# A 16-bit look-up of the chosen places with a tree of additions, and one gate product for eight tokens

### Which function is being tuned?

```python
def peer_layer(xn, w_pq, sub_keys, expert_u, expert_v):
    qp = (xt @ w_pq).reshape(t, PEER_HEADS, 2, PEER_QDIM // 2)
    scores = jnp.einsum('thpd,hpkd->thpk', qp, sub_keys).astype(jnp.float32)
    s_top, i_top = lax.top_k(scores, PEER_TOPK)
    cand = (s_top[:, :, 0, :, None] + s_top[:, :, 1, None, :]).reshape(t, PEER_HEADS, PEER_TOPK * PEER_TOPK)
    cand_idx = (i_top[:, :, 0, :, None] * PEER_NKEYS + i_top[:, :, 1, None, :]).reshape(t, PEER_HEADS, PEER_TOPK * PEER_TOPK)
    best, pos = lax.top_k(cand, PEER_TOPK)
    idx = jnp.take_along_axis(cand_idx, pos, axis=-1)
    gate = jax.nn.softmax(best, axis=-1).astype(xn.dtype)
    ...
        u = expert_u[ib]
        h = jax.nn.gelu(jnp.einsum('lkd,ld->lk', u, xb), approximate=False)
        return jnp.einsum('lk,lkd->ld', gb * h, expert_v[ib])
```

### What was edited?

The look-up's comparison and product work on 16-bit numbers (F16) in place of 32-bit ones, with the indices stored in pairs and a table of 16 x 16 numbers laid down once by ScalarE. Its sum over 16 candidates becomes a tree of four additions. The one-hot rows of eight tokens stand in one order for the step, so that the gates' product is one instruction of 2048 elements in place of two of 1024. The costs in `peer_order` are set anew, which moves the places of tiles and dot products in the list.

```diff
-            costs = [3.0] * 5 + [2.0] + [1.6] * 5 + [5.4, 4.4, 2.4, 4.4, 8.0]
-            one_step, one_dot, early = 1.65, 1.4, 92
+            costs = [3.0] * 5 + [2.4] + [1.6] * 5 + [4.8, 3.1, 1.4, 3.1, 8.0]
+            one_step, one_dot, early = 1.45, 1.4, 92
...
+                e.activation(self.iota_a, bc(c("iota")[:, 0:16].unsqueeze(2), [128, 16, 16]), ACT.Copy)
...
                 if i == 5:
                     w.wait_ge(*V.now())
-                    e.tensor_copy(self.F16, self.I16.rearrange("p g k -> p (g k)"))
+                    Iv = self.I16.rearrange("p (h s) k -> p s h k", s=2)
+                    for r in range(2):
+                        e.tensor_copy(self.F16[:, r], bc(Iv[:, r].unsqueeze(3), [128, 8, 16, 2]))
...
                 if i in (11, 13):
...
-                    e.tensor_tensor(self.EQ, bc(self.HF[r].rearrange("p (h k) -> p h k", h=8).unsqueeze(3), [128, 8, 16, 16]),
-                                    bc(it16.unsqueeze(1).unsqueeze(1), [128, 8, 16, 16]), ALU.is_equal).then_inc(V.sem, V.up())
+                    e.tensor_tensor(self.EQ, bc(self.AB[r].unsqueeze(2), [128, 8, 16, 16]),
+                                    bc(self.iota_a.unsqueeze(1), [128, 8, 16, 16]), ALU.is_equal).then_inc(V.sem, V.up())
                 if i in (12, 14):
...
-                    e.tensor_tensor(self.EQ, self.EQ, bc(Fv[:, :, r, :].unsqueeze(2), [128, 8, 16, 16]), ALU.mult).then_inc(
-                        V.sem, V.up())
+                    e.tensor_tensor(self.EQ.rearrange(pairs, d=2), self.EQ.rearrange(pairs, d=2),
+                                    bc(self.F16[:, r].rearrange("p h a d -> p (h a) d").unsqueeze(2), [128, 128, 8, 2]),
+                                    ALU.mult).then_inc(V.sem, V.up())
+                    for n in (8, 4, 2):
+                        w.wait_ge(*V.now())
+                        e.tensor_tensor(self.EQ[:, :, 0:n, :], self.EQ[:, :, 0:n, :], self.EQ[:, :, n:2 * n, :],
+                                        ALU.add).then_inc(V.sem, V.up())
...
-                    e.tensor_reduce(self.IX[r].rearrange("p (h k) -> p h k", h=8), self.EQ, AX.X, ALU.add).then_inc(
-                        V.sem, V.up())
+                    e.tensor_tensor(self.IX[r].rearrange("p (h k) -> p h k", h=8), self.EQ[:, :, 0, :], self.EQ[:, :, 1, :],
+                                    ALU.add).then_inc(V.sem, V.up())
...
-                e.tensor_scalar(a, A0, MAGIC, None, ALU.subtract).then_inc(V.sem, V.up())
+                e.tensor_scalar(a, A0, MAGIC, None, ALU.subtract)
+                e.tensor_scalar(self.AB[0].rearrange("p h k -> p (h k)"), A0, MAGIC, None, ALU.subtract).then_inc(V.sem, V.up())
...
-                for g in range(2):
-                    names = [(self.tag, "one_hot", i)] if g else []
-                    oh = OH[:, g, 1:2, :, :].rearrange("p x t (i d) -> p x t i d", d=2)
-                    e.tensor_tensor(GO[:, g, :, :, :].rearrange("p x t (i d) -> p x t i d", d=2), bc(oh, [128, 2, 4, 64, 2]),
-                                    bc(self.RG[:, 2 * i + g, :, :, :].unsqueeze(3), [128, 2, 4, 64, 2]), ALU.mult).then_inc(
-                                        V.sem, V.up(*names))
+                e.tensor_tensor(GO.rearrange("p x t (i d) -> p x t i d", d=2),
+                                bc(OH[:, 1:2, :, :].rearrange("p x t (i d) -> p x t i d", d=2), [128, 2, 8, 64, 2]),
+                                bc(self.RG[:, i, :, :, :].unsqueeze(3), [128, 2, 8, 64, 2]), ALU.mult).then_inc(
+                                    V.sem, V.up((self.tag, "one_hot", i)))
```

More of the change, by code:

```diff
@@ L1163, in __init__ @@
                 self.PD = [at_(o + 5120 + 128 * r, 128) for r in range(4)]
-                self.EQ = at_(o + 6144, 2048).rearrange("p (h a b) -> p h a b", h=8, a=16)
+                self.EQ = at_(o + 6144, 1024).bitcast(F16).rearrange("p (h a k) -> p h a k", h=8, a=16)
                 self.C2 = at_(o + 2048, 8 * PAIRS).rearrange("p (h n) -> p h n", h=8)
@@ L1168, in __init__ @@
                 self.I16 = at_(o + 256, 256).bitcast(U32).rearrange("p (g k) -> p g k", g=16)
-                self.F16 = at_(o + 512, 256)
+                self.F16 = at_(o + 512, 256).bitcast(F16).rearrange("p (s h a d) -> p s h a d", s=2, h=8, d=2)
+                self.iota_a = at_(o + 1024, 128).bitcast(F16).rearrange("p (a k) -> p a k", a=16)
+                self.AB = [at_(o + 1152 + 64 * r, 64).bitcast(F16).rearrange("p (h k) -> p h k", h=8) for r in range(2)]
                 self.BV = at_(o + 768, 128).rearrange("p (h k) -> p h k", h=8)
                 self.BP = at_(o + 896, 128).bitcast(U32).rearrange("p (h k) -> p h k", h=8)
-                self.HF = [at_(o + 1280 + 128 * r, 128) for r in range(2)]
+                self.HF = at_(o + 1280, 128)
                 self.IX = [at_(o + 1536 + 128 * r, 128) for r in range(2)]
@@ L1176, in __init__ @@
                 o += 2048
-                self.RT = at_(o, 768).bitcast(F16).rearrange("p (g r t d) -> p g r t d", r=2, t=4, d=2)
-                self.RG = at_(o + 768, 768).bitcast(F16).rearrange("p (g x t d) -> p g x t d", x=2, t=4, d=2)
+                self.RT = at_(o, 768).bitcast(F16).rearrange("p (g r t d) -> p g r t d", r=2, t=8, d=2)
+                self.RG = at_(o + 768, 768).bitcast(F16).rearrange("p (g x t d) -> p g x t d", x=2, t=8, d=2)
                 self.iota16 = at_(o - 64, 64).bitcast(F16)
@@ L1181, in __init__ @@
                 self.GS = [at_(4096 * r, 4096).rearrange("p (i t) -> p i t", t=32) for r in range(2)]
-                self.OH = [at_(10240 + 2048 * r, 1024).bitcast(F16).rearrange("p (g r t i) -> p g r t i", g=2, r=2, t=4)
+                self.OH = [at_(10240 + 2048 * r, 1024).bitcast(F16).rearrange("p (r t i) -> p r t i", r=2, t=8)
                            for r in range(3)]
-                self.GO = [at_(11264 + 2048 * r, 1024).bitcast(F16).rearrange("p (g x t i) -> p g x t i", g=2, x=2, t=4)
+                self.GO = [at_(11264 + 2048 * r, 1024).bitcast(F16).rearrange("p (x t i) -> p x t i", x=2, t=8)
                            for r in range(3)]
@@ L1352, in spread_pe @@
                         matmuls(e, ps[:, t * 128:(t + 1) * 128],
-                                [(OH[:, g, 0, t, :], GO[:, g, x, t, :]) for x in range(2)], *names)
+                                [(OH[:, 0, 4 * g + t, :], GO[:, x, 4 * g + t, :]) for x in range(2)], *names)
             def down_pe(self, e, w):
@@ L1406, in act @@
                         key = (tag, "rt", a)
-                        gs = slice(32 * a - 32, 32 * a)
+                        gs = slice(16 * a - 16, 16 * a)
                         w.wait_ge(*at_point("ps", key))
                         for r in range(2):
-                            src = psum(key)[:, 128 * r:128 * r + 128].rearrange("p (g t) -> p g t", t=4).unsqueeze(3)
-                            e.activation(self.RT[:, gs, r, :, :], bc(src, [128, 32, 4, 2]), ACT.Copy).then_inc(
+                            src = psum(key)[:, 128 * r:128 * r + 128].rearrange("p (g t) -> p g t", t=8).unsqueeze(3)
+                            e.activation(self.RT[:, gs, r, :, :], bc(src, [128, 16, 8, 2]), ACT.Copy).then_inc(
                                 A.sem, A.up((tag, "routes", a)))
-                        src = psum(key)[:, 256:384].rearrange("p (g t) -> p g t", t=4).unsqueeze(3)
-                        e.activation(self.RG[:, gs, 0, :, :], bc(src, [128, 32, 4, 2]), ACT.Copy, scale=GATE).then_inc(
+                        src = psum(key)[:, 256:384].rearrange("p (g t) -> p g t", t=8).unsqueeze(3)
+                        e.activation(self.RG[:, gs, 0, :, :], bc(src, [128, 16, 8, 2]), ACT.Copy, scale=GATE).then_inc(
                             A.sem, A.up(("high", key)))
@@ L1486, in dve @@
                             e.scalar_tensor_tensor(
-                                out=self.RG[:, gs, 1, :, d], in0=psum(key)[:, 256:384].rearrange("p (g t) -> p g t", t=4),
+                                out=self.RG[:, gs, 1, :, d], in0=psum(key)[:, 256:384].rearrange("p (g t) -> p g t", t=8),
                                 scalar=GATE, in1=self.RG[:, gs, 0, :, d], op0=ALU.mult, op1=ALU.subtract).then_inc(
@@ L1515, in pick @@
                     r = (i - 11) // 2
-                    it16 = c("iota")[:, 0:16]
+                    if r == 0:
+                        w.wait_ge(*self.pt("iota4"))
                     w.wait_ge(*V.now())
-                    e.tensor_tensor(self.EQ, bc(self.HF[r].rearrange("p (h k) -> p h k", h=8).unsqueeze(3), [128, 8, 16, 16]),
-                                    bc(it16.unsqueeze(1).unsqueeze(1), [128, 8, 16, 16]), ALU.is_equal).then_inc(V.sem, V.up())
+                    e.tensor_tensor(self.EQ, bc(self.AB[r].unsqueeze(2), [128, 8, 16, 16]),
+                                    bc(self.iota_a.unsqueeze(1), [128, 8, 16, 16]), ALU.is_equal).then_inc(V.sem, V.up())
                 if i in (12, 14):
                     r = (i - 11) // 2
```

(26 more changed lines are left out.)

### What did one profiled run look like?

One profiled execution on the slowest core, in us unless ns is written; L12 is line 12 of the kernel. 1 busy time (PEld: TensorE's weight loads), 2 busy tenths in 40 slices (PEclk: granted clock), 3 DMA queues, 4 the chain that ended last, 5 costly groups with the idle time before them and its releaser, 6 DMA issues.

```text
span 3666.1 us, 47405 instructions
## 1 busy us (share of the span) xinstructions
PE 3425.9 (93%) x19255; PEld 3030.1 (83%) x19255; DVE 2656.3 (72%) x4558; ACT 1408.2 (38%) x1890; POOL 824.5 (22%) x534
## 2 busy tenths in 40 slices
PE   6999998999999999999998889789988999999998
PEld 5968678899999999788887776778988899888887
DVE  3346544269878797788888487459898897788887
ACT  4324542232232565333333435433332466333333
POOL 0000000004343231243332000002443331233332
PEclk9999999999999999999999999889999999999999
DMA  3202123249988899899997120216887899999996
GB/s 127 81 24 81 46 86 110 81 160 322 321 285 309 288 331 331 341 352 363 357 360 262 52 70 6 98 63 217 292 277 262 284 334 325 351 368 365 352 364 236
DMA packets 373518, 855.62 MB, mean 233 GB/s; under 512 B 22514, under 2 KB 237346, under 8 KB 340147
## 3 DMA queue, kind: packets, MB, share of 16 engines
q1 hardware_dynamic: 299570, 584.12, 45.6%
q0 software_dynamic: 73728, 268.47, 20.3%
HBM read 746.58 MB, written 105.93 MB: 233 GB/s over the span
## 4 chain that ended last, share of the span: by engine, by line
PE 71%; DVE 18%; DMA 5%; ACT 4%; issue 1%; POOL 0%; SPq 0%; DVEq 0%; POOLq 0%; ACTq 0%
PE ps L292 40%; PE ps L1372 28%; DVE parts L275 4%; DVE scr L1600 3%; DMA scr<-in_w_ada 2%; PE ps L314 1%; DMA scr<-in_p_rows_u,cst 1%; DVE scr L1643 1%; DVE scr L1635 1%; ACT parts L267 1%; DVE scr L2161 1%; DMA hbuf<-scr 1%; DVE scr L2159 1%; ACT scr L1438 1%; DVE scr L1581 1%
## 5 line engine op out<-in xcount | busy, mean ns | idle before, releaser
L292 PE MATMUL ps<-ht_hi,parts 128*128 128x384 f32 (+1 forms) x5008 | 1391.1, 354 | 60.3 <-DVE parts L275 55.9
L292 PEld LDWEIGHTS ps<-ht_hi,parts 128*128 128x128 f32 x5008 | 938.8, 193 | 108.3 <-DVE parts L275 62.3
L275 DVE TENSOR_TENSOR parts<-ring,parts 128x2048 fp32r<-128x2048 f32 (+1 forms) x317 | 724.3, 2286 | 386.7 <-ACT parts L267 385.0
L267 ACT ACTIVATE parts<-ring 128x2048 fp32r<-128x2048 f32 (+1 forms) x317 | 606.3, 1913 | 827.7 <-PE ps L1372 675.8
L292 PE MATMUL ps<-ht_lo,parts 128*128 128x384 f32 (+1 forms) x2504 | 878.4, 351 | 0.0
L320 ACT ACTIVATE scr<-ps 128x384 f32<-128x384 f32 (+2 forms) x497 | 244.1, 504 | 1077.5 <-PE ps L292 996.9
L1726 POOL DMA_INDIRECT scr<-in_p_rows_u,cst x256 | 428.6, 1674 | 1013.0 <-DVE scr L1600 656.5
L1726 POOL DMA_INDIRECT scr<-in_peer_v,cst x256 | 376.2, 1470 | 754.9 <-DVE xres L1617 611.2
L1372 PE MATMUL ps<-parts,ht_hi 128*128 128x512 f32 x2304 | 530.8, 391 | 5.7 <-DVE ht_hi L1690 5.7
L1372 PE MATMUL ps<-parts,ht_lo 128*128 128x512 f32 x2304 | 528.9, 390 | 7.3 <-DVE ht_lo L1690 7.3
L1372 PEld LDWEIGHTS ps<-parts,ht_hi 128*128 128x128 f32 x2304 | 434.6, 189 | 96.8 <-DVE ht_hi L1690 6.3
(11 more groups left out here) (233 smaller groups left out, 2561.5 us busy)
## 6 DMA issues: line engine op xcount, KB each, us to landing
ring<-in_peer_u SPq DMA_DIRECT2D x128, 1024.0 KB
ring<-in_peer_v SPq DMA_DIRECT2D x128, 1024.0 KB
hbuf<-scr SPq DMA_DIRECT2D x128, 384.0 KB
gbuf<-scr SPq DMA_DIRECT2D x96, 512.0 KB
scr<-gbuf SPq DMA_DIRECT2D x64, 768.0 KB, 9.4
scr<-hbuf SPq DMA_DIRECT2D x64, 768.0 KB, 11.7
ring<-in_w_in SPq DMA_DIRECT2D x35, 1024.0 KB
scr<-in_w_ada SPq DMA_DIRECT2D x48, 512.0 KB
```

Of the source, the lines that this page charges most:

```text
L267: e.activation(halves(m)[0], slot_view(m)[:, 0:units[m][0]], ACT.Copy).then_inc(A.sem, A.up(("hi", m)))
L275: e.tensor_tensor(lo, slot_view(m)[:, 0:units[m][0]], hi.bitcast(F32), ALU.subtract).then_inc(V.sem, V.up(("lo", m), ("slot", m)))
L292: ins = e.matmul(ps, l, r, start=(i == 0), stop=(i == n - 1))
```

### What were the times without the change?

| what | us |
|---|---|
| median of three runs | 3658.6 |
| the profiled execution's own time | 3667.88 |
| its span in the trace | 3666.1 |
| TensorE busy | 3425.9 (93%) |
| VectorE busy | 2656.3 (72%) |
| layer 1, choosing, 690 to 1225: TensorE / VectorE busy | 512.98 / 400.61 of 535 |
| layer 1, spreading, 1225 to 1480: TensorE / VectorE busy | 242.36 / 209.20 of 255 |
| layer 2, spreading, 2870 to 3100: TensorE / VectorE busy | 212.37 / 209.64 of 230 |

### What was predicted before the run?

TensorE was taken to set the end of most of the kernel, waiting on VectorE where choosing crowds it. Gains of about 15, 3 and 10 us sum to 28 us, giving 3631 us, range 3614 to 3649.

### Faster or slower?

Faster: a run takes 0.52% less time than it did.

The changed kernel takes 3649.27 us (median of 17 runs, 3638.63 to 3657.68); the kernel before took 3666.39 us in the same runs. The ratio is 0.9948, with a 95% interval of 0.9937 to 0.996: faster by 0.5%, some 17 to 19 us. VectorE is busy 2608.9 us (before: 2656.3), TensorE 3414.6 us (before: 3425.9) with the same 19,255 products.

A forecast was written before the change was run, and what follows sets the result against it.

The forecast's parts named there:

- The look-up's price: In the two choosings, each of 16 look-ups falls from 6.87 to 4.13 us of VectorE, saving 44 us in all.
- What of it lies on the path: Of VectorE's savings, about 15 of 19.5 us shorten layer 2's choosing and about 3 us layer 1's.
- two products become one: In the spreadings, one 1.219 us gates' product replaces two of 0.688 us: 0.157 us for 96 steps, 15 us.
- the sum: Whole kernel: about 15 and 3 us from the choosings and 10 from the spreadings, 28 us gained.
- its way to the other side: Reordered list puts subtractions behind longer choosing; TensorE's L275 waits grow by 30 us, giving 3672 us; slower had chance 0.04.
- a term for the spreadings: In the two spreadings, where TensorE waits for the gates' product, about 10 of 15 us saved lie on the path.

### Why was the prediction right in direction and too high in its gain?

It forecast 28 us of gain and 3631 us (range 3614 to 3649). Measured were 17 us between the medians, 3649.27 us, in runs in which the kernel before took 3666.39 us and not the 3658.6 us it started from. The ratio 0.9948 on 3658.6 us would be 3639.6 us.

The main cause of the gain is the shorter look-up in layer 2's choosing, the stage in which VectorE picks experts while TensorE multiplies tiles that VectorE has to complete. With the 32-bit look-up put back in that layer alone the kernel went from 0.9948 to 0.9978 of the time before, which is 11 of the 19 us by the ratio; TensorE's waits for the tiles' low parts in that stage rose from 32.7 to 45.9 us.

- **The look-up's price held.** Forecast was 4.13 us for one in 16 bits; the rows of the changed kernel add up to 4.15 us. VectorE's busy time in the two choosings fell by 20.1 us (layer 2) and 19.8 us (layer 1), forecast were 19.5 each.
- **What of it lies on the path held in layer 2.** Forecast were 15 us in layer 2's choosing and 3 in layer 1's. With the new operations and the old order of the list, where each stage has the same tile products as before, they were 16.7 and 1.4 us. Putting the old look-up back cost about 11 us in layer 2. In layer 1 it cost about 3 us, which is not told from nothing, and 7.9 us of the stage in the one trace, so the 3 us there are neither confirmed nor refuted. In layer 1 TensorE was the fuller engine and VectorE's 19.8 freed us became 17.6 us of idle time.
- **The failed step: two products become one, 0.157 us a step and 15 us in all.** This took twice the mean of one product, 688 ns, as what the pair costs. The pair overlaps and takes 1.29 us in the trace before too, where 192 products are busy 124.2 us and not 132.1. From start to start one product in its place saves 0.07 us a step, about 7 us in all, so VectorE lost 47.4 us in the whole kernel and not 54. Two thirds of 15 us were booked as gain in the spreadings, the stages of the one-hot rows; with the new operations and the old order of the list the two spreadings were 2.8 us shorter, and putting two products back cost about 3 us, neither clear of noise.
- **A cost that the sum left out: one load moved behind the stores.** The prediction had the reordered list as its way to the other side, by longer runs of picks ahead of the tiles' subtractions, with waits that grow by 30 us. That did not come: those waits fell from 43.3 to 32.7 us in layer 2's choosing. (Its 3672 us does not follow from its own terms either: 28 us of gain and 30 us of added waits make 3661 us.) But the list put the load of one tile in each layer behind four stores in the DMA queue, so TensorE waited 4.8 and 5.0 us at the end of the two spreadings. This is why the total wait for the tiles' low parts stood at 62.0 us although it had fallen where the change acts. With that load issued ahead of the stores, and nothing else altered, the kernel reached 0.9908 of the time before instead of 0.9948, about 15 us.
- **The new order as a whole is worth little either way.** With the old operations it took 1.0009 of the time before (1.0 to 1.0018); with the new operations the old order gave 0.9938 instead of 0.9948, about 4 us, within the intervals. As the one load cost about 15 us, the rest of the new order would have to have brought about 11 us. That is an estimate from the ratios 0.9938 and 0.9908, and where the 11 us come from is not shown.

So the forecast of 28 us missed the measured 17 to 19 by a term for the spreadings that was some 7 us too large and by some 4 us for the new order. That the new order cost so little is luck: the sum had neither the load's 15 us nor what stands against them.

Set against the changed kernel, taking back the look-up cost about 3 us in layer 1 and 11 us in layer 2, and the two products about 3 us, 17 of the 19 us. Taken back together, with the order left as it is, the operations cost about 22 us.

### What carries over to other kernels?

Work taken from an engine that is not the bottleneck pays most in the stage where the bottleneck waits for it: the same 20 us of VectorE's work were worth about 11 us in one layer and about 3 us, not told from nothing, in the other. Where two instructions without a wait between them are to be merged, read the distance from one start to the next, not the sum of their means; a group whose busy time is less than its count times its mean overlaps with itself. When a schedule is retuned for shorter operations, look at what it does to the order within the DMA queue: moving one load ahead of four stores gained about 15 us in the new order, almost as much as the whole change, though going back to the old order, which also has the load ahead of them, gained only some 4 us.

### What did the runs show of the hardware?

The new wait of TensorE at the end of layer 2's spreading, while a tile's load came late, cost more than its length. The timeline of TensorE around the wait of 5.0 us in the changed kernel (start us, us, operation, idle time before it):

```profile
3087.47 0.34 PE L292 MATMUL ps<-ht_hi,parts 128*128 128x384 f32 x1
3092.83 0.69 PE L292 MATMUL ps<-ht_hi,parts 128*128 128x384 f32 x1 [5.03 <-DVE parts L275]
3093.32 0.53 PE L292 MATMUL ps<-ht_lo,parts 128*128 128x384 f32 x1
3093.64 0.85 PE L292 MATMUL ps<-ht_hi,parts 128*128 128x384 f32 x2
...
3098.41 0.51 PE L292 MATMUL ps<-ht_hi,parts 128*128 128x384 f32 x2
```

The busy time of the stretches before the wait, behind it and after that (length, PE, PEld, DVE, ACT, POOL in us, granted clock, DMA share, GB/s):

```profile
3080.00:3087.47 7.47, 7.47 (x45) 7.47 (x44) 0.00 (x0) 0.01 (x1) 0.00 (x0) 1.00 1.08 351
...
3092.83:3098.41 5.58, 5.58 (x17) 5.58 (x18) 3.32 (x3) 1.07 (x1) 0.00 (x0) 0.50 1.01 377
3098.41:3104.00 5.59, 5.54 (x32) 5.22 (x31) 0.00 (x0) 0.51 (x2) 0.00 (x0) 1.00 0.50 208
```

Before the wait TensorE was busy without a gap, with 45 products in 7.47 us, 0.17 us each, and the granted clock was 1.00, the level of 2.4 GHz. Behind the wait they start 0.32 us apart at a granted clock of 0.50, the level of 1.2 GHz, until after 5.58 us of unbroken work they are back at 0.17 us and 1.00 from 3098.41 us on. The 17 products between cost 5.6 us instead of about 2.9, so the wait of 5.0 us took some 7.7 us, close to the 7.4 us that this stage gained when the load was issued ahead of the stores. The Trainium skill ("TensorE: Matmul & The Clock Gate", section "Part 1: The HAM clock gate") names these two levels and says that activity releases the lower one; the trace agrees, with 0.32 us a product at the one and 0.17 us at the other.
